# Sample states of a gated recurrence written sample by sample into the tile of the spread values, and their outputs computed behind the next head's first level

## The chip, the cores and the metric

The kernel runs on one core of one Trainium2 chip. The metric is the device time of one execution in microseconds (us), here the median of three runs. All the engines of the core work on one program: PE (TensorE) multiplies matrices, ACT (ScalarE) and DVE (VectorE) read its results out of PSUM, POOL (GpSimd) does elementwise work beside them, and SP (SyncE) issues the DMAs.

## The reference, cut to what matters

One step of a two-layer decoder: 1024 prompt tokens and, beside them, 8 samples of one token each. The first layer is a gated recurrence of 8 heads with a state of 128 by 128 for each; the second is sliding-window attention.

```python
u = _rmsnorm(h, norm_g) @ w_in            # q, f, i, g: 4 x 1024 columns
q = silu(q); k = (1 - lb) * sigmoid(-f); v = i
# _chunked_gated_recurrence, for each head:
#   S_t = diag(f_t) S_{t-1} + k_t v_t^T ;  o_t = S_t^T q_t
o = _rmsnorm(o, gnorm)                    # over the 128 values of a head
y = (o * silu(g)) @ w_out                 # second product, residual added
```

A sample has one token, so for it the recurrence is one update of the state given as input, S_new = f * S_old + k v^T, and one product S_new^T q. Both the new state and the output leave the kernel. That is 8 samples times 8 heads of 128 by 128 states.

## The kernel before

All large products run on PE with weights and activations cut into a high and a low part: three matmuls of 128 by 128 weights over 344 columns for each of 8 slices of the inner dimension make a `unit` (24 matmuls, L1655). The recurrence of a head runs between the units of the next head. The loop `for it in range(HEADS + 1)` has nine slots in each turn, and every engine's program goes through the same slots in the same order. In turn `it`, PE computes the nine units of head `it` (f, q and v, three column ranges each), the recurrence of head `r = it - 1`, and in slot 0 the output of head `p = it - 2`:

- slot 0: one unit, then `head_output(p)` (the groups O0 and O1 of L1736 and L1739, then OS), then `diagonal(r)` (D0 to D3, L1699);
- slots 1 to 6: one unit, then `level(r, slot)` (L1 to L6, L1714). Level l needs q and k as scaled after the level before (`update_q` on DVE, L1219; `update_k` on POOL, L714). Slot 2 also turns v (VT0 and VT1), and slots 7 and 8 turn k and sum the chunks (L1725);
- `it == 8` has no gate products of a next head. In slot m + 1 PE sums the squares of head m's outputs (`head_sums`, L1753), ACT makes their scale (`norm_head`), SP sends the 1032 scales through memory to all partitions (`head_scale`, L527 and L536, the tile RN, which is the memory of FG), and DVE applies them in slot m + 2 (`apply_norm`, L1264). DVE does this ahead of evacuating the next slot's unit.

OS is the samples' output: 8 matmuls over 128 columns (L1745), each with the q of one sample copied over 32 weight columns, so that four of them stand side by side in the array. ACT copies the result to OSR (L885), and SP sends it through memory (`sample_outputs`, L519, L522) into the last 8 columns of A.

The sample states of a head, SS, stand as (key, value, sample), the sample innermost. SP loads them (L495), POOL multiplies them with f (L720, slot 4), DVE multiplies the spread values VD with k into VK (L1235, slot 6) and adds VK to SS in place (L1243), and SP stores SS (L501). VD holds the samples' v on all partitions, loaded in `sample_values` through memory (L513).

Each result of PE that a helper reads is a group with a PSUM bank of its own. The five banks R0 to R4 are given in turn by the group's place in the list GROUPS, and a group waits until the group five places ahead of it has been read. SP is one queue in program order: a wait in it holds all that stands behind it.

What sets the start of the diagonal are these lines of DVE, and the wait of PE for `q1_done`:

```python
if r:
    dve.wait_ge(group_done, group_value(r - 1, "O1"))
odd = QM[:, :, 32:48]
...
nc.vector.tensor_tensor(odd, QM[:, :, 1:32:2], gates[:, :, :, 1], ALU.mult).then_inc(q1_done, 1)
```

Of the kernel before, what the change touches and what calls it, by code (L numbers as in the profile page):

```python
# [21 lines left out]
P = 128  # L22
KT = D // P
SEQ, DEC = 1024, 8
T = SEQ + DEC
# [3 lines left out]
HEADS = 8  # L29
# [26 lines left out]
def turn_groups(it):  # L56

    slots = [[] for _ in range(9)]
    tail, rec = it - 2, it - 1
    if 0 <= tail < HEADS:  # L60
        slots[0] += [("O0", tail, "act"), ("O1", tail, "act"), ("OS", tail, "act")]
    if 0 <= rec < HEADS:
        slots[0] += [(f"D{i}", rec, "dve") for i in range(NC // 2)]
        for s in range(1, NL):
            slots[s].append((f"L{s}", rec, "dve"))
        slots[2] += [("VT0", rec, "act"), ("VT1", rec, "act")]
        slots[7] += [("T0", rec, "act"), ("T1", rec, "act")]
        slots[8] += [("S0", rec, "state"), ("S1", rec, "state")]
    if it == HEADS:
        for m in range(HEADS - 1):  # L70
            slots[m + 1].append(("N", m, "act"))
    if it == HEADS + 1:
        slots[2].append(("N", HEADS - 1, "act"))
    return [g for s in slots for g in s]
# [57 lines left out]
def build(nc, ctx, ins, outs):  # L132
    fp32, fp32r, bf16, u8 = mybir.dt.float32, mybir.dt.float32r, mybir.dt.bfloat16, mybir.dt.uint8
    ALU, ACT = mybir.AluOpType, mybir.ActivationFunctionType
    AX = mybir.AxisListType
    x_d, w_d, gain_d, lbl_d, st_d, lmask_d, imask_d, ident_d, cs_d, amask_d, smask_d, sink_d, sinks_d, kc_d, vc_d, xt_d, xs_d = ins
    y_d, stp_d, sts_d, kwin_d, vwin_d = outs
# [44 lines left out]
    VD, VK = sb("VD", [P, T], fp32, ra), sb("VK", [P, T], fp32, ra)  # L182
# [5 lines left out]
    SS = sb("SS", [P, P, DEC], fp32, ra)  # L188
    QDEC = sb("QDEC", [P, 2, DEC], fp32, ra)
# [87 lines left out]
    group_done = sem("group_done")  # L277
# [123 lines left out]
    def group_value(r, name):  # L401
        return GINDEX[name, r] + 1
# [7 lines left out]
    def bank(r, name):  # L410
        return R[GINDEX[name, r] % NBANK_R]
# [54 lines left out]
    def _(sp):  # L466
# [23 lines left out]

        def states(r):
            if r:
                sp.wait_ge(sts_out, 16 * r)
                sp.wait_ge(group_done, group_value(r - 1, "OS"))
            sp.dma_start(SS[:], st_d[r]).then_inc(ss_in, 16)  # L495

        def store_states(r):
            sp.wait_ge(st_step, NC * (r + 1))
            sp.dma_start(stp_d[r], ST[:, NC - 1, :]).then_inc(stp_out, 16)
            sp.wait_ge(ss_done, r + 1)  # L500
            sp.dma_start(sts_d[r], SS[:]).then_inc(sts_out, 16)  # L501

        states(0)
        load_weights(3)
# [1 line left out]
        def sample_values(r):  # L506

            sp.wait_ge(unit_read, 9 * r + 9)
            sp.dma_start(vs_d[r], RAWV[:, SEQ:T]).then_inc(vs_out, 16)
            if r:  # L510
                sp.wait_ge(ss_prod, 2 * r)
            sp.wait_ge(vs_out, 16 * (r + 1))
            sp.dma_start(VD[:, 0:SEQ], vs_d[r].rearrange("e b -> (e b)").unsqueeze(0).broadcast_to([P, SEQ])  # L513
                         ).then_inc(vd_in, 16)
# [294 lines left out]
    def _(act):  # L809
# [68 lines left out]
        def copy_head(p):  # L878
            for name, cols in (("O0", half(0)), ("O1", half(1))):
                act.wait_ge(group_done, group_value(p, name))  # L880
                nc.scalar.activation(A[:, p, cols], bank(p, name)[:], ACT.Copy).then_inc(read_act, 1)
            act.wait_ge(group_done, group_value(p, "OS"))
            if p:
                act.wait_ge(os_out, 16 * p)
            nc.scalar.activation(OSR[:], bank(p, "OS")[:, 0:2 * P], ACT.Copy).then_inc(read_act, 1)  # L885

        def square_head(m):
            if m == 0:
                act.wait_ge(ss_prod, 2 * (HEADS - 1))
            else:  # L890
                act.wait_ge(group_done, group_value(m - 1, "N"))
            act.wait_ge(read_act, READ_COUNT["OS", m])
            act.wait_ge(os_in, 16 * (m + 1))
            nc.scalar.activation(SQN[:], A[:, m, :], ACT.Square).then_inc(sqn_done, 1)
# [9 lines left out]
        def gate_sigmoid(m):  # L904
            act.wait_ge(unit_read, GATE_UNITS * 3 + NU * m + 3)
            if m < 2:
                act.wait_ge(ss_done, HEADS)
            else:
                act.wait_ge(g_done, m - 1)
            nc.scalar.activation(SG[m % 2][:], GT[m][:], ACT.Sigmoid).then_inc(g_sig, 1)  # L910
# [28 lines left out]
        for it in range(HEADS + 1):  # L939
            p, r = it - 2, it - 1  # L940
            for slot in range(9):
                if slot % 3 == 0 and (it or slot):
                    prepare(3 * it + slot // 3 + 2)
                if slot == 0 and it == HEADS:
                    nc.scalar.preload_act_table_set("natural_log_exp_and_others")
                if slot == 1 and p >= 0:
                    copy_head(p)
                if slot == 3 and r >= 0:
                    copy_turned(r, "VT", VH[:].rearrange("p c w -> p (c w)"))
                if slot == 3 and it < HEADS:  # L950
                    gates(it)
                if slot == 6 and it < HEADS:
                    query_gate(it)
                if slot == 8 and r >= 0:
                    copy_turned(r, "T", KTT[:, 0:SEQ])
                if it == HEADS and 1 <= slot < HEADS:
                    square_head(slot - 1)
                if it == HEADS and slot >= 2:
                    norm_head(slot - 2)
        prepare(N_G + 5)  # L960
        copy_head(HEADS - 1)
        square_head(HEADS - 1)
        norm_head(HEADS - 1)
        nc.scalar.preload_act_table_set("sigmoid_and_others")
# [172 lines left out]
    def _(dve):  # L1137
# [102 lines left out]
        def decode_add(r):  # L1240
            dve.wait_ge(ss_prod, 2 * r + 2)
            dve.wait_ge(ss_decayed, r + 1)
            nc.vector.tensor_tensor(SS[:], SS[:], VK[:, 0:SEQ].rearrange("p (e b) -> p e b", b=DEC), ALU.add  # L1243
                                    ).then_inc(ss_done, 1)

        def chunk_states(r):
# [389 lines left out]
    def _(pe):  # L1636
# [21 lines left out]
        def unit(n, i):  # L1658
            start_unit(n, i)
            for k in range(KT):  # L1660
                for p in range(3):
                    ins = product(n, i, k, p)
            ins.then_inc(unit_done, 1)
# [65 lines left out]
        def head_output(r):  # L1729
            pe.wait_ge(*read_value(r, f"L{NL - 1}"))  # L1730
            pe.wait_ge(upd_q, NL * r + NL)
            for i in range(2):
                b = open_group(r, f"O{i}")
                for c in range(4 * i, 4 * i + 4):
                    cols = b[:, (c % 4) * P:(c % 4 + 1) * P]
                    ins = nc.tensor.matmul(cols, VH[:, c, :], AT[:, c, :], start=True, stop=(c == 0))  # L1736
                    if c:
                        pe.wait_ge(st_step, NC * r + c)
                        ins = nc.tensor.matmul(cols, ST[:, c - 1, :], QU[:, c * P:(c + 1) * P], start=False, stop=True)  # L1739
                ins.then_inc(group_done, 1)  # L1740
            pe.wait_ge(ss_done, r + 1)
            b = open_group(r, "OS")
            for n in range(DEC):
                j, v = divmod(n, 4)
                ins = nc.tensor.matmul(b[32 * v:32 * v + 32, j * P:(j + 1) * P],  # L1745
                                       QDEC[:, r % 2, n:n + 1].broadcast_to([P, 32]), SS[:, :, n], start=True, stop=True)
            ins.then_inc(group_done, 1)

        def head_sums(m):
# [37 lines left out]
        for it in range(HEADS + 1):  # L1787
            p, r = it - 2, it - 1
            for slot in range(9):
                if it == 0 and slot == 5:  # L1790
                    spread_scale()
                if it or slot >= NU:
                    unit(3 * it + slot // 3, slot % 3)
                if slot == 0 and p >= 0:
                    head_output(p)
                if r >= 0:
                    if slot == 0:
                        diagonal(r)
                    if 0 < slot < NL:
                        level(r, slot)  # L1800
                    if slot == 2:
                        pe.wait_ge(unit_read, 9 * r + 9)
                        transposed(r, "VT", RAWV)
                    if slot == 7:
                        pe.wait_ge(upd_k, NL * r + NL)
                        transposed(r, "T", K[r % 2])
                    if slot == 8:
                        chunk_sums(r)
                if it == HEADS and 1 <= slot < HEADS:
                    head_sums(slot - 1)  # L1810
        unit(N_G + 3, 0)
        head_output(HEADS - 1)
        unit(N_G + 3, 1)
        unit(N_G + 3, 2)
        unit(N_G + 4, 0)
# [277 lines left out]
```

## Time and profile before

| | before |
|---|---|
| three runs | 985.81, 986.50, 986.68 us |
| profiled execution | 986.06 us |
| its span, first to last instruction | 984.3 us |
| granted clock of PE, mean | 0.994 |
| busy: PE, DVE, POOL, ACT | 962.6, 575.5, 406.1, 381.5 us |

The span is what the trace shows; 1.8 us lie around it. PE is busy for 98% of the span. Busy time is a union: matmuls overlap one another, so the time of a group of matmuls is the distance from its first start to the start of what follows, not its number times its mean duration.

### The profile page before, as it was taken

The page shows a single profiled execution, that of the slowest core. Times are in us where ns is not written, and L with a number is a line of the kernel's source. Part 1 is how long each engine was busy: PE and PEld are TensorE (multiplying, and loading weights), DVE is VectorE, ACT ScalarE, POOL GpSimd, SP SyncE. Part 2 cuts the span into 40 slices and gives each one's busy share as a digit, 9 for nine tenths or more (in the row PEclk, how much of TensorE's full clock was granted, in tenths as well). Part 3 has the DMA queues.
Part 4 walks back from the last instruction along what each step waited for, and adds up shares of the span by engine and source line. Part 5 has one row for each costly group of instructions (what it writes and reads, how often), then busy time and mean ns, then how long its engine had stood idle before and what let it go on. Part 6 is the DMA issues. An engine that isn't in the chain of part 4 may idle for free.

```text
span 984.3 us, 23596 instructions
## 1 busy us (share of the span) xinstructions
PE 962.6 (98%) x9958; PEld 902.5 (92%) x9958; DVE 575.5 (58%) x1194; ACT 381.5 (39%) x767; POOL 406.1 (41%) x296
## 2 busy tenths in 40 slices
PE   6999999999999999999999999999999999999996
PEld 6989999999999999899999999999998888788896
DVE  6455555555464645656943244456667867977634
ACT  7521323231313133424432223442127767866423
POOL 2365445454636363612225541441104534445343
PEclk9999999999999999999999999999999989999998
DMA  9522222223131313332324422321112212432104
GB/s 365 178 66 62 73 69 66 78 58 99 36 111 28 108 45 91 117 104 66 135 87 154 146 87 72 127 66 58 51 43 82 71 62 80 120 101 72 48 30 144
DMA packets 52922, 89.97 MB, mean 91 GB/s; under 512 B 15720, under 2 KB 34760, under 8 KB 52688
## 3 DMA queue, kind: packets, MB, share of 16 engines
q1 hardware_dynamic: 52816, 88.46, 28.0%
q8 instruction: 79, 1.29, 0.5%
q14 instruction: 27, 0.22, 0.1%
HBM read 70.80 MB, written 17.64 MB: 90 GB/s over the span
## 4 chain that ended last, share of the span: by engine, by line
PE 93%; DMA 2%; ACT 1%; DVE 1%; issue 1%; POOL 1%; SPq 0%; POOLq 0%; ACTq 0%; DVEq 0%
PE G L1655 65%; PE G L1952 9%; PE R L1714 3%; PE R L1883 2%; PE R L1897 2%; PE R L1736 1%; PE R L1725 1%; PE R L1917 1%; PE R L1739 1%; PE R L1927 1%; PE R L1655 1%; PE R L1686 1%; PE R L1745 1%; DMA FG<-head_scales 1%; PE R L1699 1%
## 5 line engine op out<-in xcount | busy, mean ns | idle before, releaser
L1655 PE MATMUL G<-XH,WH 128*128 128x344 f32 x1176 | 382.6, 328 | 7.5 <-ACT XH L916 7.5
L1655 PE MATMUL G<-XL,WH 128*128 128x344 f32 x1176 | 375.3, 321 | 2.2 <-DVE KE L1150 1.5
L1655 PEld LDWEIGHTS G<-XH,WH 128*128 128x128 f32 x1176 | 221.4, 189 | 15.8 <-issue 12.5
L1655 PE MATMUL G<-XH,WL 128*128 128x344 f32 x744 | 235.6, 320 | 0.0
L1655 PEld LDWEIGHTS G<-XL,WH 128*128 128x128 f32 x1176 | 221.1, 189 | 5.1 <-issue 3.7
L683 POOL TENSOR_TENSOR WL<-WR,WH 128x1024 fp32r<-128x1024 f32 x40 | 103.2, 2581 | 159.3 <-ACT WH L827 159.3
L1655 PEld LDWEIGHTS G<-XH,WL 128*128 128x128 f32 x744 | 139.7, 188 | 0.0
L1655 PE MATMUL G<-XL,WL 128*128 128x344 f32 x432 | 138.4, 320 | 0.0
L827 ACT ACTIVATE WH<-WR 128x1024 fp32r<-128x1024 f32 x58 | 61.3, 1056 | 182.5 <-PE G L1655 156.7
L714 POOL TENSOR_TENSOR K<-K,FP 128x512 f32<-128x512 f32 x48 | 76.5, 1594 | 91.1 <-PE R L1714 91.1
L760 POOL TENSOR_TENSOR SP<-SP,small 128x1024 f32<-128x1024 f32 (+1 forms) x32 | 57.2, 1787 | 114.9 <-DVE small L1504 114.9
L1655 PEld LDWEIGHTS G<-XL,WL 128*128 128x128 f32 x432 | 81.2, 188 | 0.8 <-issue 0.6
L1055 ACT ACTIVATE SP<-SP,small 128x256 f32<-128x256 f32 (+1 forms) x128 | 61.7, 483 | 32.6 <-DVE small L1493 32.6
L677 POOL TENSOR_TENSOR WR<-WR,gain 128x1024 f32<-128x1024 f32 x18 | 36.7, 2045 | 60.8 <-DMA WR<-w 60.8
L1655 PE MATMUL G<-GR,WH 128*128 128x344 f32 x192 | 61.3, 320 | 0.0
L1655 PE MATMUL G<-GR,WL 128*128 128x344 f32 x192 | 61.3, 320 | 0.0
L1655 PE MATMUL G<-AR,WH 128*128 128x344 f32 x192 | 61.3, 319 | 0.0
L1493 DVE CUSTOM_DVE_ANT_0 SP<-R,amask,sink 128x256 f32<-128x256 f32 (+1 forms) x128 | 52.0, 462 | 3.3 <-PE R L1883 2.8
L1952 PE MATMUL G<-XL,WH 128*128 128x344 f32 x144 | 48.0, 333 | 0.4 <-DVE AR L1612 0.4
L1150 DVE TENSOR_TENSOR RAWQ<-G,RB 128x344 f32<-128x344 f32 x24 | 12.4, 516 | 59.9 <-PE G L1655 59.9
L1952 PE MATMUL G<-XL,WL 128*128 128x344 f32 x144 | 46.0, 319 | 0.0
L1952 PE MATMUL G<-AR,WH 128*128 128x344 f32 x144 | 45.9, 319 | 0.0
(269 smaller groups left out, 1694.6 us busy)
## 6 DMA issues: line engine op xcount, KB each, us to landing
WR<-w SPq DMA_DIRECT2D x58, 512.0 KB, 3.8
A<-x SPq DMA_DIRECT2D x8, 516.0 KB, 7.0
FG<-head_scales SPq DMA_DIRECT2D x8, 516.0 KB, 3.7
RESO<-x SPq DMA_DIRECT2D x8, 516.0 KB, 4.7
h_spill<-H SPq DMA_DIRECT2D x8, 516.0 KB, 3.0
gate_spill<-EV SPq DMA_DIRECT2D x24, 172.0 KB, 2.0
RES<-h_spill SPq DMA_DIRECT2D x24, 172.0 KB, 2.6
y<-H SPq DMA_DIRECT2D x24, 172.0 KB, 1.9
```

The lines of the kernel that those rows point to most:

```text
L677: nc.gpsimd.tensor_tensor(WR[:, n % 3], WR[:, n % 3], gain[:, kind, :].unsqueeze(2).broadcast_to([P, KT, P]), ALU.mult).then_inc(gained, 1)
L683: nc.gpsimd.tensor_tensor(WL[:, n % 3], WR[:, n % 3], WH[:, n % 3].bitcast(fp32), ALU.subtract).then_inc(lo_pool, 1)
L714: nc.gpsimd.tensor_tensor(low, low, decay(l, 1).unsqueeze(2).broadcast_to([P, SEQ // (2 * h), h]), ALU.mult).then_inc(upd_k, 1)
L760: nc.gpsimd.tensor_tensor(sp_, sp_, small[:, q % 2, 4, :].unsqueeze(2).broadcast_to([P, 4, keys.stop - keys.start]), ALU.mult).then_inc(p_ ...
L827: nc.scalar.activation(WH[:, n % 3], WR[:, n % 3], ACT.Copy).then_inc(hi_done, 1)
L1055: nc.scalar.activation(SP_[q % 2][:, i, keys], SP_[q % 2][:, i, keys], ACT.Exp, bias=sm[:, 0, i:i + 1], scale=-1.0, accum_out=sm[:, 2, i:i ...
L1493: ins = nc.vector.tensor_tensor_reduce(out=SP_[q % 2][:, i, keys], in0=ps[:, keys], in1=amask[:, keys], scale=1.0, scalar=sink[:, h + i:h ...
L1655: return nc.tensor.matmul(U[unit_bank(NU * n + i)][:, 0:TU], w[:, n % 3, k, :], x[:, seg(i)], start=(k == 0 and p == 0), stop=(k == KT - 1 ...
L1714: ins = nc.tensor.matmul(b[v * w + shift:v * w + w - h + shift, first // 2:(first + w) // 2].rearrange("p (n h) -> p n h", h=h), K[r % 2][ ...
L1883: ins = nc.tensor.matmul(R[v][u:u + 64, 2 * P * jj + u:2 * P * jj + u + 192], pair(A, q)[rows, jj, u:u + 64], KNEG[rows, tok.start + u:tok ...
L1897: ins = nc.tensor.transpose(R[2 + u][:, cols], SP_[q % 2][rows, i, kb * P:(kb + 1) * P], ident[rows, rows])
L1952: return nc.tensor.matmul(G[unit_bank(u)][:, 0:TU], wt[:, k, :], x, start=(w == 0), stop=(w == 11))
```

## The change

Three things change.

1. `decode_add` reads SS and VK as before but writes the new states into VD, in the order (sample, value): the 8 samples of one value are written 128 elements apart. OS then reads 128 adjacent elements for each sample (before: one of every 8). The store takes VD, and the output tensor and its reshaping on the host follow.
2. The OS group leaves `head_output`. `sample_output(p)` runs in slot 1, after level 1 of head r; for the last head it stays right behind `head_output`. ACT's copy goes from slot 1 to slot 2. In the list of groups OS moves too.
3. The waits follow. VD is now read by the store and by OS, so its next load waits for both; the load of SS waits for the add alone, but stands behind that of VD in SP's queue. The first gate products, which reuse VD, wait for both readers as well.

```diff
-        slots[0] += [("O0", tail, "act"), ("O1", tail, "act"), ("OS", tail, "act")]
+        slots[0] += [("O0", tail, "act"), ("O1", tail, "act")]
...
+        slots[1 if tail < HEADS - 1 else 0].append(("OS", tail, "act"))
...
         def states(r):
             if r:
-                sp.wait_ge(sts_out, 16 * r)
-                sp.wait_ge(group_done, group_value(r - 1, "OS"))
+                sp.wait_ge(ss_done, r)
...
-            sp.dma_start(sts_d[r], SS[:]).then_inc(sts_out, 16)
+            sp.dma_start(sts_d[r], VD[:, 0:SEQ]).then_inc(sts_out, 16)
...
             if r:
-                sp.wait_ge(ss_prod, 2 * r)
+                sp.wait_ge(sts_out, 16 * r)
+                sp.wait_ge(group_done, group_value(r - 1, "OS"))
             sp.wait_ge(vs_out, 16 * (r + 1))
             sp.dma_start(VD[:, 0:SEQ], vs_d[r].rearrange("e b -> (e b)").unsqueeze(0).broadcast_to([P, SEQ])
...
-                act.wait_ge(ss_done, HEADS)
+                act.wait_ge(sts_out, 16 * HEADS)
+                act.wait_ge(group_done, group_value(HEADS - 1, "OS"))
...
+                if slot == 2 and p >= 0:
+                    copy_samples(p)
...
-            nc.vector.tensor_tensor(SS[:], SS[:], VK[:, 0:SEQ].rearrange("p (e b) -> p e b", b=DEC), ALU.add
+            nc.vector.tensor_tensor(VD[:, 0:SEQ].rearrange("p (b e) -> p e b", b=DEC), SS[:],
+                                    VK[:, 0:SEQ].rearrange("p (e b) -> p e b", b=DEC), ALU.add
...
+        def sample_output(r):
             pe.wait_ge(ss_done, r + 1)
             b = open_group(r, "OS")
...
-                                       QDEC[:, r % 2, n:n + 1].broadcast_to([P, 32]), SS[:, :, n], start=True, stop=True)
+                                       QDEC[:, r % 2, n:n + 1].broadcast_to([P, 32]), VD[:, n * P:(n + 1) * P],
+                                       start=True, stop=True)
...
+                    if slot == 1 and p >= 0:
+                        sample_output(p)
```

PE's order in the first turn that has both heads (`it` = 2, slots 0 and 1), before. R0 to R4 are the banks, QM and K the operands of the diagonal, and the two rows before OS are the end of O1:

```order
L1736 MATMUL R2<-AT_76,VH_77 128x128
L1739 MATMUL R2<-QU_75,ST_78 128x128
L1745 MATMUL R3<-SS_79,QDEC_80 32x128 x8
L1699 MATMUL R4<-QM_71,K1_72 32x48 x8
L1699 MATMUL R0<-QM_71,K1_72 32x48 x8
L1699 MATMUL R1<-QM_71,K1_72 32x48 x8
L1699 MATMUL R2<-QM_71,K1_72 32x48 x8
...
L1714 MATMUL R3<-QU_75,K1_72 30x16 x32
L1655 MATMUL G2<-XH_50,WH_55 128x344
```

And the same place in the changed kernel (the lines are numbered anew: 1745 and 1748 are the two of O1, 1708 the diagonal, 1723 the level, 1755 OS, 1664 the unit):

```order
L1745 MATMUL R2<-AT_76,VH_77 128x128
L1748 MATMUL R2<-QU_75,ST_78 128x128
L1708 MATMUL R3<-QM_71,K1_72 32x48 x8
L1708 MATMUL R4<-QM_71,K1_72 32x48 x8
L1708 MATMUL R0<-QM_71,K1_72 32x48 x8
L1708 MATMUL R1<-QM_71,K1_72 32x48 x8
...
L1723 MATMUL R2<-QU_75,K1_72 30x16 x32
L1755 MATMUL R3<-VD_73,QDEC_80 32x128 x8
L1664 MATMUL G2<-XH_50,WH_55 128x344
```

The 8 matmuls of OS have left the place between O1 and the diagonal, and stand between level 1 and the unit of slot 2; the diagonal's banks have moved up by one.

SP's queue in turn 8, before, with the semaphores that each DMA waits for:

```order
L509 DMA sample_values<-RAWV_65 128x8 [waits unit_read]
L513 DMA VD_73<-sample_values 128x1024 [waits vs_out,ss_prod]
L495 DMA SS_79<-states 128x1024 [waits group_done,sts_out]
L519 DMA sample_outputs<-OSR_109 4x2x128 [waits read_act]
L522 DMA A_53<-sample_outputs 128x8x1 [waits os_out]
L527 DMA head_scales<-RNQ_110 4x258 [waits rn_done]
```

And in the changed kernel:

```order
L511 DMA sample_values<-RAWV_65 128x8 [waits unit_read]
L516 DMA VD_73<-sample_values 128x1024 [waits vs_out,group_done,sts_out]
L497 DMA SS_79<-states 128x1024 [waits ss_done]
L522 DMA sample_outputs<-OSR_109 4x2x128 [waits read_act]
L525 DMA A_53<-sample_outputs 128x8x1 [waits os_out]
L530 DMA head_scales<-RNQ_110 4x258 [waits rn_done]
```

The order of the DMAs is the same. The wait for OS (`group_done`) has moved from the load of SS to that of VD, one place ahead, and what it waits for is a slot later on PE; the copy that L522 (before L519) waits for is later with it.

## Rows read from the trace of the kernel before

**Rows 1.** The page: busy time, share of the span, instructions of PE.

```profile
PE 962.6 (98%) x9958; PEld 902.5 (92%) x9958; DVE 575.5 (58%) x1194; ACT 381.5 (39%) x767; POOL 406.1 (41%) x296
```

**Rows 2.** Timeline, turn 2: start us, duration us, engine, line; idle in brackets.

```profile
99.20 1.11 PE L1745 MATMUL R<-SS,QDEC 128*32 128x128 f32 x16
99.41 0.70 DVE L1206 TENSOR_TENSOR QM<-QM,FG 128x512 f32<-128x512 f32 x1 [2.86 <-PE R L1739]
100.18 0.78 PEld L1699 LDWEIGHTS R<-QM,K 128*32 128x32 f32 x64 [0.38 <-issue]
```

**Rows 3.** Timeline, turn 8, the seventh and last of these places.

```profile
383.71 0.70 DVE L1206 TENSOR_TENSOR QM<-QM,FG 128x512 f32<-128x512 f32 x1 [2.86 <-PE R L1739]
384.48 0.78 PEld L1699 LDWEIGHTS R<-QM,K 128*32 128x32 f32 x64 [0.38 <-issue]
```

**Rows 4.** Groups by line and form, PE, 80 to 440 us: busy us, mean ns.

```profile
L1739 PE MATMUL R<-QU,ST 128*128 128x128 f32 x112 | 21.7, 275 | 0.0
L1745 PE MATMUL R<-SS,QDEC 128*32 128x128 f32 x128 | 8.9, 408 | 0.0
```

**Rows 5.** Timeline, end of the last head: OS, then a unit.

```profile
436.10 1.11 PE L1745 MATMUL R<-SS,QDEC 128*32 128x128 f32 x16
437.14 0.42 PE L1655 MATMUL G<-XH,WH 128*128 128x344 f32 x1
```

**Rows 6.** Timeline, slot 1 of turn 7, and slot 1 of turn 8.

```profile
341.91 0.73 PE L1714 MATMUL R<-QU,K 128*30 128x16 f32 x64
342.57 0.43 PE L1655 MATMUL G<-XH,WH 128*128 128x344 f32 x1
...
389.30 0.73 PE L1714 MATMUL R<-QU,K 128*30 128x16 f32 x64
...
390.47 0.42 PE L1655 MATMUL G<-XH,WH 128*128 128x344 f32 x1
```

**Rows 7.** Timeline of DVE at 130 us: the add and what follows.

```profile
131.98 1.23 DVE L1243 TENSOR_TENSOR SS<-SS,VK 128x1024 f32<-128x1024 f32 x1
137.85 0.52 DVE L1150 TENSOR_TENSOR RAWV<-G,RB 128x344 f32<-128x344 f32 x1 [2.88 <-PE G L1655]
```

**Rows 8.** Timeline of SP's queue in turn 3: the A load, then the weights.

```profile
152.35 0.37 SPq L522 DMA_DIRECT2D A<-sample_outputs  x1
161.91 14.45 SPq L470 DMA_DIRECT2D WR<-w  x2
```

**Rows 9.** Timeline of SP's queue in turn 8.

```profile
385.27 0.54 SPq L519 DMA_DIRECT2D sample_outputs<-OSR  x1
389.55 0.37 SPq L522 DMA_DIRECT2D A<-sample_outputs  x1
392.51 0.54 SPq L527 DMA_DIRECT2D head_scales<-RNQ  x1
394.22 0.32 SPq L536 DMA_DIRECT2D FG<-head_scales  x1
```

**Rows 10.** DMA view, 384 to 400 us: KB, median us to landing.

```profile
A<-sample_outputs SPq DMA_DIRECT2D x1, 4.0 KB, 3.6
```

**Rows 11.** Timeline of DVE in turn 8.

```profile
398.20 2.17 DVE L1264 SCALAR_TENSOR_TENSOR A<-A,gain,FG 128x1032 f32<-128x1032 f32 x1 [1.66 <-DMA FG<-head_scales]
401.05 0.69 DVE L1219 TENSOR_TENSOR QU<-QU,FP 128x512 f32<-128x512 f32 x1
406.97 1.41 DVE L1264 SCALAR_TENSOR_TENSOR A<-A,gain,FG 128x1032 f32<-128x1032 f32 x1 [4.59 <-DMA FG<-head_scales]
408.73 2.46 DVE L1219 TENSOR_TENSOR QU<-QU,FP 128x512 f32<-128x512 f32 x1
```

**Rows 12.** Timeline of PE in turn 8: levels 4, 5 and 6.

```profile
405.40 0.70 PE L1714 MATMUL R<-QU,K 128*16 128x16 f32 x64
411.25 0.46 PE L1714 MATMUL R<-QU,K 128*32 128x32 f32 x32 [0.65 <-DVE QU L1219]
416.83 0.69 PE L1714 MATMUL R<-QU,K 128*64 128x64 f32 x16 [0.67 <-DVE QU L1219]
```

**Rows 13.** Timeline of POOL in turn 8: the states' product.

```profile
407.25 3.39 POOL L720 TENSOR_TENSOR SS<-SS,DECC 128x1024 f32<-128x1024 f32 x1
```

More of the change, by code:

```diff
@@ L65, in turn_groups @@
             slots[s].append((f"L{s}", rec, "dve"))
+    if 0 <= tail < HEADS:
+        slots[1 if tail < HEADS - 1 else 0].append(("OS", tail, "act"))
+    if 0 <= rec < HEADS:
         slots[2] += [("VT0", rec, "act"), ("VT1", rec, "act")]
@@ L881, in copy_head, with copy_samples @@
                 nc.scalar.activation(A[:, p, cols], bank(p, name)[:], ACT.Copy).then_inc(read_act, 1)
+        def copy_samples(p):
             act.wait_ge(group_done, group_value(p, "OS"))
@@ L961, in _ @@
         copy_head(HEADS - 1)
+        copy_samples(HEADS - 1)
         square_head(HEADS - 1)
@@ L1812, in _ @@
         head_output(HEADS - 1)
+        sample_output(HEADS - 1)
         unit(N_G + 3, 1)
@@ L2080 @@
     arrays = {k: np.ascontiguousarray(a) for k, a in arrays.items()}
-    outs = {"y": (P, KT, T), "stp": (HEADS, P, P), "sts": (HEADS, P, P, DEC), "kwin": (P, P + DEC),
+    outs = {"y": (P, KT, T), "stp": (HEADS, P, P), "sts": (HEADS, P, DEC * P), "kwin": (P, P + DEC),
             "vwin": (P, P + DEC)}
@@ L2090 @@
     kw, vw = (got[n].reshape(2, 64, P + DEC).transpose(2, 0, 1) for n in ("kwin", "vwin"))
-    return (y[:SEQ][None], y[SEQ:][:, None], got["stp"][None, None], got["sts"].transpose(3, 0, 1, 2)[None],
+    return (y[:SEQ][None], y[SEQ:][:, None], got["stp"][None, None], got["sts"].reshape(HEADS, P, DEC, P).transpose(2, 0, 1, 3)[None],
             kw[:P][None], vw[:P][None], kw[P:][:, None], vw[P:][:, None])
```

## The prediction

> **What bounds the kernel now.** I read the page first: PE is busy for 98% of the span [rows 1]. So whatever is added to PE's program costs its full time, unless it falls where PE would have waited. The second view was the timeline at the place that OS leaves. The reader should see that PE goes from O1 to OS to the diagonal without an idle time worth the name, and yet that something else sets the diagonal's start [rows 2]. The third was turn 8, where the chain of waits leaves PE and runs through the DMAs of the scales [rows 9, 11, 12].
>
> **The place that OS leaves.** DVE may not write the new QU before O1 has read the old one, so L1206 starts when O1 ends, at 99.41, after 2.86 us of waiting for the line of O1 (L1739). It ends at 100.11, and the diagonal's first weight load starts at 100.18, 0.07 us later. The diagonal waits for L1206. OS fills exactly this gap, from 99.20 on; its weight loads are done early, which is the 0.38 us of "issue" before the diagonal's [rows 2]. In turn 8 the two times are again 383.71 + 0.70 = 384.41 and 384.48 [rows 3]; the five places between show the same. If OS goes away, O1 ends as before, L1206 starts and ends as before, and the diagonal starts at the same time. **The removal gives nothing, seven times**: a busy microsecond becomes an idle one. A restart out of idleness may cost a few hundredths each, which I leave in the range.
>
> **The place it comes to.** Between level 1 and the unit of slot 2 PE has no wait [rows 6], so OS costs there what it takes. What it takes changes with the reading. Before, OS followed by a unit takes 437.14 - 436.10 = 1.04 us [rows 5]. The mean matmul record is 408 ns against 275 ns for L1739, which has the same 128 columns, adjacent [rows 4]; the reading of every eighth element is the difference that I see. The nearest row for adjacent reading is `head_sums`: it too stands between level 1 and a unit, in blocks of 32 weight columns, four side by side. Its 4 matmuls over 258 columns stream 1032 columns, those of OS 8 x 128 = 1024. It makes the distance from level 1 to the unit 390.47 - 389.30 = 1.17 us instead of 342.57 - 341.91 = 0.66 [rows 6], so it costs 0.51 us. I take 0.51 for OS. The bounds are 1.04 (the layout changes nothing) and 0.17 (OS's 16 records at the rate of level 1's 64 in 0.66 us, as if only their issue counted). Sum: seven heads x 0.51 = **+3.6 us**. The last head's OS stays where it was, with no diagonal and no DVE behind it: 0.51 - 1.04 = **-0.5 us**.
>
> The Trainium skill (SBUF — State Buffer, "Door 1: The DMA port swizzle") says that SBUF is read in lines of 16 bytes and wants at least two accesses to a line for full rate; SS is read 32 bytes apart. On the reading side [rows 4] agree. By the same rule the add, which now writes 512 bytes apart on DVE, could become slower, and this speaks against the change; no row here shows such a write.
>
> **The add.** 1.23 us now [rows 7]. At the lower end I take no gain (the same 1024 elements), at the upper one twice that. In turns 1 to 7 even 2.46 us is absorbed: the evacuation of slot 8 comes after 2.88 us of idle time [rows 7]. In turn 8 it would lie in DVE's chain between two L1264 and could cost up to 1.2 us. I take 0 and keep 1.2 for the range.
>
> **SP's queue in turns 2 to 7.** OS ends some 6 us later (a unit of 4 us, level 1, the four groups of the diagonal), so the loads of VD and SS and the samples' outputs go out 6 us later. The next weights in the queue leave at 161.91, 9.5 us behind the A load at 152.35, since POOL frees their buffer only then [rows 8]: 3 us of cover stay. DVE has read VD by the add, which begins 31.8 us after the diagonal (131.98 - 100.18) [rows 2, 7], and POOL reads SS 22.8 us after it (407.25 - 384.48) [rows 3, 13], against loads of some 4 us. Cost nothing.
>
> **Turn 8.** Here the queue has less cover, since `head_scale(0)` stands behind the samples' outputs. OS ends near 390.5 instead of 384.6. The OSR store goes out at 391.4 instead of 385.27; the A load needs it landed, 4.28 us later (389.55 - 385.27) [rows 9]: 395.6. The scales' store, at 392.51 before, now follows at 396.0, and queues behind the A load, which takes 3.6 us to land [rows 10]: about 399.2. The load of the scales is then issued at 399.2 instead of 394.22 and lands 3.98 us later (398.20 - 394.22) [rows 9, 11], at 403.2. L1264 runs to 404.5, and after the unit's evacuation the scaling of QU for level 4 is done at about 405.6, where it was 401.05 + 0.69 = 401.74 [rows 11]. Level 4 comes at 405.40 + 0.51 = 405.9 [rows 12]: just in time. All the slack of this chain is used up, and it cannot catch up, since one round of it (a load of 3.8 us, from these rows, and an L1264 of at least 1.3 us) is as long as one slot.
>
> The next load goes at 404.6 and lands at 408.4. By then POOL has begun L720, at 407.8. Before, the L1264 at 406.97 came first; L720 waited for it and took 3.39 us, and the QU product at 408.73 waited for L720 and took 2.46 us instead of 0.69 [rows 11, 13]. Now L1264 waits for L720, which alone needs 2.4 us, until 410.2; it ends at 411.5, evacuation and QU take 1.1 us more, and level 5 starts at 412.65. It was 411.25 [rows 12]; of the 1.4 us, 0.5 is the shift that I have counted, so 0.9 is new. Level 6 repeats this with POOL's next weight product in place of L720. The load goes at 411.5 and lands at 415.3, L1264 ends behind POOL near 417.8, QU near 418.9: 418.95 against 416.83 [rows 12], a further 0.7. Together **+1.6 us**, with 0 as the lower bound (if the first load lands a microsecond or two earlier) and 3 as the upper one (if DVE is late for the chunk states at the turn's end too).
>
> The Trainium skill (SBUF — State Buffer, "SBUF: two separate sides") describes the port pair of DVE and POOL as a lock held for a whole instruction. The 2.46 us of [rows 11] beside L720 agree.
>
> **Sum.** 3.6 - 0.5 + 1.6 = +4.7 us on the profiled 986.06 us, which is 990.8. The median of the runs stands 0.4 us above that execution, so I say 991.0.
>
> **Rivals.**
>
> 1. *Turn 8 keeps its slack.* The first scale load lands early enough, and levels 5 and 6 wait for POOL as before: +3.1 us, 989.2 to 989.6. For it: the landing at 403.2 is put together from landings in another company. Against: the A load leaves 6 us later for certain, and L1264 at 398.20 was already waiting for the DMA, 1.66 us [rows 11].
> 2. *Slow reading stays, or turn 8 does worse.* If OS costs 1.04 us in its new place: 7 x 1.04 + 1.6 = 8.9, 995.4 with the median's offset. If DVE is late for the chunk states (+1.4), or the add doubles (+1.2): 992.0 to 992.6. Against the first: [rows 4].
> 3. *Faster.* The diagonal is set free by PE finishing OS, not by L1206. Then taking OS away starts it earlier by up to OS's time, the seven moves cancel, and each of the 8 heads saves 1.04 - 0.51 = 0.53 us: -4.2 us, 982.3. It decides whether L1206 ends before OS's stream by more than the 0.07 us of waking; in all seven places it does not. The tensor QM is what the diagonal reads, so I see no way round.
> 4. *No change that counts.* OS at its lower bound of 0.17: 7 x 0.17 - 0.87 = +0.3, and no loss in turn 8: 986.8. A part of this is enough. Against: `head_sums`, with the same columns, takes 0.51 [rows 6].
>
> **Chances.** The forecast, with 1 to 2.5 us lost in turn 8: 0.46. Rival 1: 0.22. Rival 2: 0.16, of it 0.05 for the slow reading. Rival 4: 0.09. Rival 3: 0.07. A measurement here tells about 0.2% (2 us) from no change; faster holds rival 3 (0.07), same rival 4 (0.09), slower the rest (0.84). The range runs from a little under rival 1, 988.9, to 993.4, the dearer form of turn 8; outside are rivals 3 and 4 and the slow reading.
>
> **What the changed profile would show.** In each of turns 2 to 8: PE idle for about 0.9 us before the diagonal, and the diagonal's load again 0.07 us after L1206. OS records near 275 ns, and the distance from level 1 to the next unit near 1.17 us in turns 2 to 7 and 1.7 in turn 8. The last OS followed by its unit after 0.5 us. In turn 8: the first scale load issued near 399, levels 5 and 6 waiting about 1.5 us each for QU. The add at 1.23 us. I am wrong if the diagonal starts before L1206's end, if OS's records stay near 400 ns, or if levels 4 to 6 wait no longer than before.

## The result, and the profile after

| | before | changed |
|---|---|---|
| median, 11 runs of each | 986.68 us | 989.50 us |
| profiled execution | 986.06 us | 990.31 us |
| its span, mean granted clock | 984.3 us, 0.994 | 988.4 us, 0.994 |

The ratio of the runs is 1.0032, with an interval of 1.0024 to 1.0040: the change makes the kernel slower by 0.3%. Timed again on another chip, the changed kernel had 990.61 us against 986.35 us, ratio 1.0045 (1.0031 to 1.0058). Forecast were 991.0 us and a loss.

The page of the changed kernel begins so (busy us, share of the span, instructions):

```profile
span 988.4 us, 23589 instructions
PE 959.2 (97%) x9958; PEld 902.1 (91%) x9958; DVE 578.5 (59%) x1194; ACT 381.7 (39%) x767; POOL 403.8 (41%) x296
```

PE works 3.4 us less than in [rows 1], and the span is 4.1 us longer. So PE waits 7.5 us more. The view of waits says where (line waited for: us in total, times, longest):

```profile
PE R L1708 <- issue: 8.0, 8, 1.5
PE R L1723 <- DVE QU L1227: 2.5, 2, 1.3
```

L1708 is the diagonal: 8 waits of 8.0 us in all, of which one, the first head's, is 1.5 us as before. L1723 are the levels: two waits of 2.5 us in all, those of levels 5 and 6 in turn 8, where [rows 12] have 0.65 and 0.67.

The timeline of the changed kernel at the place that OS left, in turn 2 (start, duration, idle in brackets). It answers to [rows 2]:

```profile
98.98 0.39 PE L1748 MATMUL R<-QU,ST 128*128 128x128 f32 x2
99.51 0.69 DVE L1214 TENSOR_TENSOR QM<-QM,FG 128x512 f32<-128x512 f32 x1 [2.86 <-PE R L1748]
100.27 0.78 PEld L1708 LDWEIGHTS R<-QM,K 128*32 128x32 f32 x64 [1.09 <-issue]
100.30 0.89 PE L1708 MATMUL R<-QM,K 128*32 128x48 f32 x64 [0.93 <-issue]
```

The start of everything lies 0.1 us later in this execution. Apart from that nothing has moved: the product for QM ends at 100.20, the diagonal's weight load follows 0.07 us later, and where OS ran there are 0.93 us of idle time. The last of these places, in turn 8, is at 387.69:

```profile
387.69 0.89 PE L1708 MATMUL R<-QM,K 128*32 128x48 f32 x64 [0.93 <-issue]
```

From the diagonal of turn 2 to that of turn 8 it is 387.69 - 100.30 = 287.39 us. Before it was 284.30: six turns with 0.515 us more each. Slot 1 of turn 7 shows what each turn gained, level 1, OS and the unit (in [rows 6] the unit follows the level after 0.66 us):

```profile
344.60 0.73 PE L1723 MATMUL R<-QU,K 128*30 128x16 f32 x64
345.19 0.64 PE L1755 MATMUL R<-VD,QDEC 128*32 128x128 f32 x16
345.76 0.42 PE L1664 MATMUL G<-XH,WH 128*128 128x344 f32 x1
```

The distance is now 1.16 us; forecast was 1.17. In turn 8, where `head_sums` stands behind OS, it is 394.08 - 392.48 = 1.60 us; forecast was 1.7. The groups by form, 80 to 445 us, answer to [rows 4] (busy us, mean ns):

```profile
L1748 PE MATMUL R<-QU,ST 128*128 128x128 f32 x112 | 21.7, 275 | 0.0
L1755 PE MATMUL R<-VD,QDEC 128*32 128x128 f32 x128 | 5.1, 277 | 0.0
```

A record of OS has gone from 408 ns to 277, the value of O1's records. The busy time, in which records that overlap count once, falls from 8.9 to 5.1 us. The last head's OS is followed by its unit after 441.54 - 440.97 = 0.57 us (before 1.04, [rows 5]):

```profile
440.97 0.64 PE L1755 MATMUL R<-VD,QDEC 128*32 128x128 f32 x16
441.54 0.43 PE L1664 MATMUL G<-XH,WH 128*128 128x344 f32 x1
```

The add was forecast at 1.23 us. The instructions of the tile VD say otherwise (ns least, median, most; first and last start):

```profile
L1251 DVE TENSOR_TENSOR VD<-SS,VK x8: 2000/2007/2050, 84.7 to 429.0; 128x1024 f32<-128x1024 f32 x8
```

Turn 8, SP's queue, which answers to [rows 9]:

```profile
399.61 0.37 SPq L525 DMA_DIRECT2D A<-sample_outputs  x1
400.02 0.54 SPq L530 DMA_DIRECT2D head_scales<-RNQ  x1
401.92 0.31 SPq L539 DMA_DIRECT2D FG<-head_scales  x1
```

Then DVE and POOL, which answer to [rows 11, 13]:

```profile
406.17 1.29 DVE L1273 SCALAR_TENSOR_TENSOR A<-A,gain,FG 128x1032 f32<-128x1032 f32 x1 [6.01 <-DMA FG<-head_scales]
407.81 0.68 DVE L1227 TENSOR_TENSOR QU<-QU,FP 128x512 f32<-128x512 f32 x1
411.43 3.02 DVE L1273 SCALAR_TENSOR_TENSOR A<-A,gain,FG 128x1032 f32<-128x1032 f32 x1 [2.33 <-DMA FG<-head_scales]
414.81 0.68 DVE L1227 TENSOR_TENSOR QU<-QU,FP 128x512 f32<-128x512 f32 x1
...
410.96 2.40 POOL L723 TENSOR_TENSOR SS<-SS,DECC 128x1024 f32<-128x1024 f32 x1
```

And PE at levels 4, 5 and 6:

```profile
409.02 0.77 PE L1723 MATMUL R<-QU,K 128*16 128x16 f32 x64
415.54 0.46 PE L1723 MATMUL R<-QU,K 128*32 128x32 f32 x32 [1.28 <-DVE QU L1227]
421.70 0.69 PE L1723 MATMUL R<-QU,K 128*64 128x64 f32 x16 [1.27 <-DVE QU L1227]
```

POOL has the states' product (410.96) before DVE has its second scaling (411.43). The scaling, 1.3 us by itself, takes 3.02 us; before, it went first and took 1.41.

### The profile page after: what moved, and what is told of

Read it like the earlier page. It is cut to its first block, busy times and chain, and to the rows that moved or that the text cites. A ratio compares the mean times of both kernels' runs of the same rounds, so it can differ in the third digit from the quotient of the medians.

```text
span 988.4 us, 23589 instructions
## 1 busy us (share of the span) xinstructions
PE 959.2 (97%) x9958; PEld 902.1 (91%) x9958; DVE 578.5 (59%) x1194; ACT 381.7 (39%) x767; POOL 403.8 (41%) x296
## 4 chain that ended last, share of the span: by engine, by line
PE 91%; DVE 2%; issue 2%; DMA 2%; ACT 2%; POOL 1%; SPq 0%; POOLq 0%; ACTq 0%; DVEq 0%
PE G L1664 65%; PE G L1966 8%; PE R L1723 3%; PE R L1897 2%; PE R L1911 2%; PE R L1745 1%; PE R L1734 1%; PE R L1748 1%; PE R L1941 1%; PE R L1664 1%; PE R L1931 1%; PE R L1695 1%; DMA FG<-head_scales 1%; PE R L1708 1%; DVE SP L1502 0%
```

## The experiments

Two distances of the trace say most, and beside them stands the time: six turns from diagonal to diagonal (turn 2 to turn 8), and the stretch from the last diagonal to the last head's OS. Each ratio is to runs of the kernel before on the same chip.

| kernel | six turns | last diagonal to last OS | median | ratio to before |
|---|---|---|---|---|
| before | 284.30 | 51.59 | | |
| changed | 287.39 | 53.28 | 989.50 | 1.0032 |
| layout alone | 284.30 | 51.58 | 985.87 | 0.9991 |
| move alone | 290.50 | 51.75 | 992.97 | 1.0068 |
| changed, early q | 281.45 | 52.02 | 982.24 | 0.9959 |
| changed, scale first | 287.43 | 52.02 | 989.43 | 1.0028 |
| before, early q | 283.74 | 51.63 | 985.45 | 0.9987 |
| layout, early q | 280.86 | 51.55 | 981.64 | 0.9951 |
| changed, early q, scale first | 281.45 | 52.19 | 982.74 | 0.9959 |
| changed, add by sample (one execution) | 287.33 | 53.54 | 989.31 | |
| changed, again | 287.31 | 53.19 | 990.61 | 1.0045 |
| changed, scale first, again | 287.51 | 52.14 | 988.99 | 1.0034 |

Where OS stands in slot 1, the stretch behind the last diagonal holds turn 8's OS as well as the last head's; where it stands behind O1, turn 8's OS lies ahead of that diagonal.

**Layout alone.** OS goes back behind O1; the rest of the change stays.

```diff
-        slots[0] += [("O0", tail, "act"), ("O1", tail, "act")]
+        slots[0] += [("O0", tail, "act"), ("O1", tail, "act"), ("OS", tail, "act")]
...
                 if slot == 0 and p >= 0:
                     head_output(p)
+                    sample_output(p)
...
-                    if slot == 1 and p >= 0:
-                        sample_output(p)
```

> The changed kernel with OS, its copy and its place in the list of groups back behind O1; only the layout of the states is new. Theory (the diagonal waits for L1206, not for OS): the diagonal's first weight load again 0.07 us after L1206 ends, so seven of the eight shorter OS gain nothing; the last one gains 0.5 us. Time 0.5 us under the kernel before at most: ratio 0.999 to 1.001. Rival (the diagonal waits for PE to finish OS): each of 8 heads gains 0.5 us, 4 us in all, ratio 0.996.

Ratio 0.9991 (0.9982 to 1.0001). The six turns take 284.30 us, to the hundredth those of before, though OS takes half the time. The timeline of turn 2 of this kernel (O1's last pair, OS, DVE's product, the diagonal; here 0.5 us later by the start of the execution):

```profile
99.42 0.39 PE L1745 MATMUL R<-QU,ST 128*128 128x128 f32 x2
99.74 0.64 PE L1752 MATMUL R<-VD,QDEC 128*32 128x128 f32 x16
99.95 0.72 DVE L1211 TENSOR_TENSOR QM<-QM,FG 128x512 f32<-128x512 f32 x1 [2.86 <-PE R L1745]
100.76 0.89 PE L1705 MATMUL R<-QM,K 128*32 128x48 f32 x64 [0.38 <-issue]
```

From O1's last pair to the diagonal it is 1.34 us (before 1.32, changed 1.32). The half microsecond that OS no longer needs has become 0.38 us of idle time. The rival, a gain of 4 us, is out.

**Move alone.** OS in slot 1 with the old layout.

```diff
-            nc.vector.tensor_tensor(VD[:, 0:SEQ].rearrange("p (b e) -> p e b", b=DEC), SS[:],
+            nc.vector.tensor_tensor(SS[:], SS[:],
...
-                                       QDEC[:, r % 2, n:n + 1].broadcast_to([P, 32]), VD[:, n * P:(n + 1) * P],
+                                       QDEC[:, r % 2, n:n + 1].broadcast_to([P, 32]), SS[:, :, n],
```

The waits for SS and VD are those of before again.

> OS in slot 1, but the states in the old layout (one of every 8 elements read, the add in place). Theory: OS costs its 1.04 us in the new place, 7.3 us for seven heads, and turn 8 adds the 1.2 us of the changed kernel: 8 to 9 us over the kernel before, ratio about 1.0085. Rival (the layout has no part in OS's time, or slot 1 hides some of it): 3 to 4 us over, ratio 1.003 to 1.004.

Ratio 1.0068 (1.0053 to 1.0082), some 6.7 us over before, and six turns take 290.50 us, 1.03 us more each. So OS costs its whole time in slot 1, in the old layout too, and the layout is worth 0.52 us a head there. The rival's 3 to 4 us are out. The theory's 8 to 9 us were too many: in turn 8 only one level waited, for 0.6 us. The A load went out 9.79 us after the last diagonal (400.54 - 390.75), where the changed kernel has 399.61 - 387.69 = 11.92, and DVE's second scaling (413.89) was again ahead of POOL's product (414.42). So the loss in turn 8 does not follow from the move alone.

**Early q, on the changed kernel.** DVE's wait for O1 goes from ahead of the product that writes QM to ahead of those that write QU.

```diff
-            if r:
-                dve.wait_ge(group_done, group_value(r - 1, "O1"))
             odd = QM[:, :, 32:48]
             gates = FG[:, 0:SEQ].rearrange("p (c n two) -> p c n two", n=16, two=2)
             nc.vector.tensor_tensor(odd, QM[:, :, 1:32:2], gates[:, :, :, 1], ALU.mult).then_inc(q1_done, 1)
+            if r:
+                dve.wait_ge(group_done, group_value(r - 1, "O1"))
             qu = QU[:].rearrange("p (c n two) -> p c n two", n=16, two=2)
```

> The changed kernel with DVE's wait for O1 moved from ahead of L1206 (which writes QM) to behind it, ahead of the two writes of QU, which alone need it. Theory (the 0.93 us of idle time ahead of each diagonal is the wait for L1206): the idle time goes, 6 to 6.5 us for seven heads less some 0.2 us each for the change of tiles, so 4.5 to 6.5 us under the changed kernel and 1.5 to 3.5 us under the kernel before, ratio 0.997 to 0.9985. Rival (PE must drain, or waits for something else there, such as a bank): under 1 us less than the changed kernel, ratio 1.002 to 1.004.

Ratio 0.9959 (0.9946 to 0.9973), 4 us under before and 7.3 us under the changed kernel's median. Six turns take 281.45 us, 0.99 us less each than in the changed kernel. The timeline of turn 2:

```profile
98.82 0.39 PE L1748 MATMUL R<-QU,ST 128*128 128x128 f32 x2
99.14 0.89 PE L1708 MATMUL R<-QM,K 128*32 128x48 f32 x64
```

The diagonal follows O1 after 0.32 us instead of 1.32. The gain is above the theory's range for two reasons. The 0.2 us that the change of tiles was to cost at each diagonal do not show, since OS too followed O1's last pair after 0.31 us (99.20 - 98.89): seven times 0.99 us are 6.9 us. And the two waits in turn 8 are back at 0.64 and 0.69 us, which I had not foreseen. In this trace the first scaling starts 397.60 - 380.59 = 17.01 us after the last diagonal (changed 406.17 - 387.69 = 18.48), and the second, at 403.47, is ahead of POOL's product at 403.78. Part of that is the samples' output, landed 3.22 us after its store (391.89 - 388.67) instead of 4.10; why it landed sooner is not shown.

**Scale first, on the changed kernel.** In turn 8 the scales of head 0 go ahead of the samples' outputs in SP's queue.

```diff
-            if it >= 2:
+            if 2 <= it < HEADS:
                 sample_outputs(it - 2)
             if it == HEADS:
                 head_scale(0)
+                sample_outputs(it - 2)
```

> The changed kernel with the scales of head 0 ahead of the samples' outputs in SP's queue in turn 8. Theory (levels 5 and 6 wait longer because the first scale load stands behind the A load): the scale load leaves about 4 us earlier, the waits of levels 5 and 6 go from 1.28 and 1.27 back to about 0.65 us each: 1.2 us less than the changed kernel. Rival (the two waits come from POOL's lock or from the shift of 3 us alone): they stay at 1.2 to 1.3 us, no difference.

The trace shows what the theory says. The scales' store is the next DMA behind the load of SS. The load of the scales goes out 3.0 us earlier than in the changed kernel, measured from the last diagonal (399.17 - 387.98 against 401.92 - 387.69); the theory had about 4. DVE's second scaling starts ahead of POOL's product again, and levels 5 and 6 wait half as long:

```profile
396.41 0.53 SPq L530 DMA_DIRECT2D head_scales<-RNQ  x1
...
410.81 1.49 DVE L1274 SCALAR_TENSOR_TENSOR A<-A,gain,FG 128x1032 f32<-128x1032 f32 x1 [3.11 <-DMA FG<-head_scales]
411.16 3.39 POOL L724 TENSOR_TENSOR SS<-SS,DECC 128x1024 f32<-128x1024 f32 x1
...
415.15 0.46 PE L1724 MATMUL R<-QU,K 128*32 128x32 f32 x32 [0.65 <-DVE QU L1228]
420.74 0.69 PE L1724 MATMUL R<-QU,K 128*64 128x64 f32 x16 [0.69 <-DVE QU L1228]
```

From the last diagonal to the last OS it is 52.02 us instead of 53.28. The time does not show it clearly: 989.43 us, ratio 1.0028 (1.0018 to 1.0039). So both kernels were run again on one chip.

> The changed kernel once more, timed on the same chip as the next run. Theory (turn 8 loses 1.2 us in every execution): its median is 1.2 us above the next run's, and its trace shows waits of 1.2 to 1.3 us at levels 5 and 6 again. Rival (the loss belongs to some executions only, or is made good later): the two medians lie within 0.5 us.

> The changed kernel with the scales of head 0 ahead of the samples' outputs, once more. Theory: 1.2 us less than the run before this one. Rival: within 0.5 us of it.

990.61 us (ratio 1.0045, 1.0031 to 1.0058) against 988.99 us (ratio 1.0034, 1.0022 to 1.0047): 1.6 us in the theory's direction, with intervals that overlap. Part of it may be the granted clock's: two of the five executions with the scales first had a mean clock of 0.996, and none of the changed kernel's. At 0.995, which both had twice, the times are 988.99 and 991.60 us with the scales first against 989.17 and 990.61. The traces repeat closely, 2.5 us of waiting at the two levels against 1.4. In all twelve traces the length of the wait goes with who starts first: where DVE's second scaling starts ahead of POOL's product (nine traces) level 5 waits 0.63 to 0.68 us, and where POOL starts first (changed, changed again, add by sample) 1.22 to 1.28. The two starts are never more than 0.53 us apart. That the order of the queue decides this in the changed kernel is shown; that it makes 1.2 us of device time is not.

**Early q, on the kernel before.** The same move of the wait, nothing else.

> The kernel before with the same move of DVE's wait (behind L1206) as in the early-q run and nothing else. Theory (in the kernel before OS in the old layout takes 1.04 us, as long as the wait for O1 and L1206 behind it, so both bind at once): freeing L1206 alone gives nothing, ratio 0.9990 to 1.0005, and the diagonal starts when OS is done. Rival (the wait for L1206 alone bound the start, PE was free long before): 3 us or more under the kernel before, ratio 0.997 or less.

Ratio 0.9987 (0.9978 to 0.9995), 1.3 us under before. The six turns are 0.56 us shorter, 0.09 us each. Both bounds were there at once, as the theory says, L1206 the later by 0.1 us; the ratio lies a little under the range given for it, and the rival's 3 us are out.

**Layout and early q.** OS behind O1 in the new layout, the wait behind the product.

> The new layout with OS in its old place behind O1, and DVE's wait moved behind L1206. Theory (once L1206 is early, every busy microsecond of PE counts wherever OS stands): OS costs 0.5 us in either place, so 8 x 0.5 = 4.2 us under the kernel before, ratio 0.9955 to 0.9965, the same as the early-q run with OS in slot 1. Rival (the place behind level 1 is better or worse by itself, by the change of tiles or the banks): 1 us or more apart from that run.

Ratio 0.9951 (0.9938 to 0.9965), 4.8 us under before. It is faster than the kernel before and the changed one. Against early q with OS in slot 1 six turns are 0.59 us shorter, 0.1 us each. The stretch behind the last diagonal is 0.47 us shorter too, but only because turn 8's OS lies ahead of that diagonal here: from the end of O1 in turn 2 (its last pair of records) to the last OS it is 432.47 - 99.28 = 333.19 us against 432.61 - 98.82 = 333.79. The place of OS is then worth 0.6 us in the trace. The medians, 981.64 and 982.24, are within each other's spread.

**Early q and scale first.** The two edits above together on the changed kernel.

> The early-q run with the scales of head 0 ahead of the samples' outputs in SP's queue too. Theory (in the early-q run levels 5 and 6 wait 0.64 and 0.69 us, POOL's lock, so the queue has its slack back): no difference from the early-q run, ratio to the kernel before 0.9950 to 0.9965. Rival (the queue still costs in timed runs, which the one profile does not show): 0.5 to 1.2 us less.

Ratio 0.9959 (0.9945 to 0.9973), as early q alone: where levels 5 and 6 already wait 0.64 and 0.69 us there is nothing left to win in the queue.

**The add, sample by sample.** The add of the changed kernel walks so that it writes adjacent elements and reads far apart.

```diff
-            nc.vector.tensor_tensor(VD[:, 0:SEQ].rearrange("p (b e) -> p e b", b=DEC), SS[:],
-                                    VK[:, 0:SEQ].rearrange("p (e b) -> p e b", b=DEC), ALU.add
+            nc.vector.tensor_tensor(VD[:, 0:SEQ].rearrange("p (b e) -> p b e", b=DEC),
+                                    SS[:].rearrange("p e b -> p b e"),
+                                    VK[:, 0:SEQ].rearrange("p (e b) -> p b e", b=DEC), ALU.add
```

> The changed kernel with the add walking sample by sample: it writes adjacent elements and reads SS and VK 32 bytes apart, where it read adjacent elements and wrote 512 bytes apart (2.0 us against 1.23 us for the old add in place). Theory (only the far writes cost): about 1.23 us. Rival (any access of DVE to a new line for each element costs): 2.0 us or more.

The rival's case, in the groups of DVE by line (busy us, mean ns):

```profile
L1251 DVE TENSOR_TENSOR VD<-SS,VK 128x1024 f32<-128x1024 f32 x8 | 18.1, 2267 | 0.3
```

2.27 us: far reads cost more than far writes (2.01), and both more than the old add (1.23). In this one execution (989.31 us) the six turns took 287.33 us and the waits of PE at levels 5 and 6 were 1.23 and 1.25 us, as in the changed kernel: so far the 0.3 us of the add lay beside other work. Behind level 6 of turn 8 it did not. There the last head's O1 waited for the chunk states of DVE, a wait that the changed kernel's traces do not have:

```profile
437.99 0.30 PEld L1749 LDWEIGHTS R<-QU,ST 128*128 128x128 f32 x2 [0.25 <-DVE ST L1265]
```

From level 6 to the last OS it is 441.09 - 421.50 = 19.59 us, where the changed kernel has 440.97 - 421.70 = 19.27 and the kernel before the same. The last scaling ahead of those states also waited longer for its DMA, so one trace does not tell how much of the 0.3 us is the add's.

## Why the prediction was right

**The place that OS leaves.** "The removal gives nothing, seven times" was right, and is now shown from three sides: halving OS in its old place changes no turn (layout alone), taking it away leaves 0.93 us of idle time (changed), and only setting QM free opens the place (early q, 0.99 us a turn). The reading of 0.07 us between two engines' rows was enough to see it.

**The place it comes to.** 0.51 us for OS, taken from `head_sums`: 0.515 us a turn measured, 1.16 us from level to unit. The restart out of idleness cost nothing that can be seen. The last head gained 1.04 - 0.57 = 0.47 us instead of 0.53.

**The layout.** That the stride explained the 408 ns was an inference from two rows; the records of 277 ns (407 ns in the move alone), and the 1.03 against 0.515 us a turn of the two kernels with OS in slot 1, show it.

**The add.** Taken at 1.23 us, measured at 2.01. This term of the forecast was mis-sized in its duration; its cost was rightly nought in turns 2 to 7, which lengthened by OS alone, and nought in turn 8 too, where level 6 to the last OS takes 19.27 us before and after. It was near its edge there: at 2.27 us, in the one trace of it, PE waited for DVE's chunk states, the loss that the forecast had feared from a late DVE. The rule of the Trainium skill (SBUF — State Buffer, "Door 1: The DMA port swizzle"), that each access to a new line costs, was the better guide here, for DVE too: 2.01 us written 512 bytes apart and 2.27 us read 32 bytes apart, against 1.23.

**SP's queue.** Nothing lost in turns 2 to 7: right, by the same 0.515 us. In turn 8 the forecast put the first scale load at 399.2 and the scaling's start at 403.2, in times of before. The last diagonal came 3.18 us later than before; less that, the trace has 398.7 and 403.0. Level 4 came just in time, as forecast. Levels 5 and 6 start at 412.36 and 418.52 by the same reckoning (forecast 412.65 and 418.95), and their new waits are 0.63 and 0.60 us instead of 0.9 and 0.7. The mechanism, POOL going ahead of DVE's scaling, is the one seen. The term +1.6 us was 1.2 in the trace. One step was wrong: the scales' store did not queue for 3 us behind the A load, but had landed 1.9 us after its issue, when the load of the scales went out. It was issued at 396.8 instead of 396.0, so two errors, 0.8 us and -1.3 us, left the load only 0.5 us early. That level 4 came just in time owes something to that luck.

**The sum.** Forecast +4.7 us against the profiled execution; the profiled executions differ by 990.31 - 986.06 = 4.25 us, and the terms as the traces have them give 7 x 0.515 - 0.47 + 1.23 = 4.4. The medians differ by 2.8 us in the first timing and 4.3 in the second. The first is nearer to rival 1, in which turn 8 costs nothing: 989.50 lies in the 989.2 to 989.6 us that rival 1 names. The three traces of the changed kernel (one of them with the add by sample) all have turn 8's waits, so rival 1's mechanism occurred in none of them. It was close, though: the move alone and early q, with the same order in SP's queue and OS in slot 1, kept the slack. The times alone do not tell the forecast from rival 1; the traces do.

## What to carry to other kernels

Work on the bottleneck engine can lie in the shadow of a wait; halving it or moving it away then gives nothing, and the new place charges in full. Before moving it, ask which rows end just before the next instruction starts on other engines, and find the operand that is really needed: here one wait, moved behind the one product that did not need it, turned 0.3% of loss into 0.4% of gain. Where two bounds lie 0.1 us apart, as in the kernel before, moving one tells little: the shorter OS alone gave a ratio of 0.9991, the early product alone 0.9987, both together 0.9951. And follow what the moved group's consumers push in an in-order queue: a DMA chain that has little cover shows it some slots later.

## What the runs showed of the hardware

- Reading the moving operand 32 bytes apart made PE's stream half as fast: 16 records of 128 columns, four side by side, took 1.03 us, and 0.515 us with adjacent elements.
- DVE's add of 1024 elements took 1.23 us with everything adjacent, 2.01 us when it wrote 512 bytes apart and 2.27 us when it read both inputs 32 bytes apart.
- Where a scaling of DVE (1.3 us by itself) and a product of POOL (2.40 us by itself) met, the one that started second ended late: 3.02 us for the scaling behind POOL, and 3.39 us for the product behind the scaling.
- Executions of one kernel differ with the mean granted clock. Of the kernel before, on the chip of layout alone, 4 executions with a mean of 0.996 averaged 985.3 us and 14 with 0.994 averaged 986.7 us. The changed kernel had 989.0 us (3 executions) and 990.3 us (5) at the same two values, 3.6 to 3.7 us more, though these were not timed beside each other. Timed beside each other, the two kernels at 0.994 had 986.45 us (6) and 990.8 us (2), 4.3 us more. Both are nearer to the traces than the difference of the first medians.
- In the twelve traces this difference lies behind the last OS: from there to the end of the span it is 546.0 to 546.7 us in the five with a mean of 0.996, and 547.4 to 548.2 us in the seven with 0.994 or 0.995. The distances in the table end ahead of it.
